# Two-layer sequence mixer on eight cores: the last modulation rows are made in the ninth head and loaded in broadcast form, and the middle stage's loads and first products are issued in the last head

## Chip, cores and metric

The kernel runs on the 8 cores of one Trainium2 chip, one batch element on each core, with no traffic between cores. The metric is device microseconds of the slowest core. A core has TensorE (PE, matrix products into the eight PSUM banks), VectorE (DVE), ScalarE (ACT), GpSimd (POOL) and SyncE (SP). DMAs are issued here by SP (a hardware queue, q1) and POOL (a software queue, q0, which can cast on the way); both run on the same 16 DMA engines of the core.

## What is computed

Two layers over 2048 latent tokens and a prefix of 256 context tokens, width 1024, inner width 2048. Each layer normalises its input, scales and shifts it by rows made from the condition (modulation), runs a mixer, and adds the result times a gate row. Latent and context tokens have their own rows.

```
for i in range(2):
    shift, scale, gate = split(silu(c) @ ada_w[i] + ada_b[i], 3)
    shift_c, scale_c, gate_c = split(silu(c_ctx) @ ada_w[i] + ada_b[i], 3)
    h  = rms(x,   norm_g[i]) * (1 + scale)   + shift
    hc = rms(ctx, norm_g[i]) * (1 + scale_c) + shift_c
    yc, y = hgrn2_mixer(...) if i == 0 else rglru_mixer(...)
    x, ctx = x + gate * y, ctx + gate_c * yc
return rms(x, final_norm_g)
```

Layer 0 is a gated linear recurrence with 16 heads of 128 channels, in both directions; layer 1 a linear recurrence over 16 groups of 128 channels, with a convolution of width 4 before it. The output product of layer 0 contracts over all 16 heads, so a token tile of it needs the outputs of every head.

## The kernel before

The text of each engine is a Python function that issues its instructions in a fixed order; the order between engines is made by semaphores (`wait_ge`) that are counted up by the instructions.

**Prologue.** The first two thirds of layer 0's modulation rows, normalising of 18 tiles of 128 tokens (2 of context, 16 latent), and their transposes `hT0`.

**Heads** (`pe_heads`, `act_heads`, `dve_heads`, `pool_heads`, `sp_heads`). The loop index `s` runs from -1 to 15. Step `s` holds the projections of head `s + 1` (`pe_proj`, 20 units `t`) and the recurrence of head `s`: transposes of keys (`pe_kt`), scores (`pe_scores`, masked by VectorE in `dve_mask`), products for the chunk states (`pe_M`, updated by VectorE in `dve_states`, scaled by GpSimd in `pool_states`), output products (`pe_out_block`), and per output block a sum of squares (`pe_ss`), its square root (`act_rstd`) and a readout (`dve_readout`). The last step, `s` = 15, has no projections. In the first eight steps one more slice of the modulation weights is loaded and multiplied (`load_wm`, `pe_wm`, `dve_wm`), and SyncE stores the resulting two rows to `mrow` in HBM; until that store has landed, ScalarE's logarithm of the next head (`act_ln`, line 1153), which writes the same memory, waits. Outputs of heads 0 to 13 go to HBM (`o0`), those of heads 14 and 15 stay in `GO`.

**The last rows** (`sp_mod_rows`, `dve_rows`, `pe_rows`, `act_rows`). At the start of step 15, when VectorE has made the last queries and keys, SyncE issues ten small loads: the products from `mrow` and the biases and norm weights, as rows on two partitions. VectorE adds and multiplies them (lines 1416 to 1420), between its first state updates and its second mask. TensorE copies each of 16 half rows to all 128 partitions by a product with a selector (line 696), in four blocks of four at `t` = 7, 11, 15 and 19 of step 15, and ScalarE evicts them (line 1057) to `gate0`, `gs1`, `sh1`, `gate1`, `fng`.

**Output weights.** GpSimd loads `wo0` (8 MB of float32, cast to bf16 on the way) at the end of step 14 (`load_wo0`). Behind the states of step 15 its queue has one slice of `wo1` to cast from HBM to HBM (`cast_wo1`) and the first weights of layer 1 (`pool_first`).

**Middle stage** (`sp_mid`, `pe_mid`, `dve_mid`, `act_mid`). For each of 18 token tiles: SyncE loads the stored head outputs `ot0` and the residual `x0` (four buffers), TensorE makes two products of 512 columns over 16 heads (line 615), VectorE applies the gate and adds (lines 1435, 1437), ScalarE makes the norm's factor, VectorE applies it (lines 1445, 1449), TensorE transposes the tile two tiles later (line 627), ScalarE evicts it to `hT1`. SyncE begins when all output products of head 15 and all broadcast products are done (lines 335, 336), TensorE when all rows are evicted (line 595). After it a barrier, layer 1 (`*_rg`) and the final output stage.

## Time and profile before

| | us |
|---|---|
| median of 3 runs (lowest, highest) | 2216.06 (2086.45, 2220.74) |
| the profiled execution | 2075.58 |
| its span, slowest core (all cores) | 2074.0 (2063.9 to 2074.0) |
| TensorE busy | 1640.6 |
| VectorE busy | 1517.8 |
| ScalarE busy | 1371.4 |
| GpSimd busy | 390.1 |

The span is the time from the first to the last instruction of a core; the profiled execution's own time includes what lies around it. The three other runs were not profiled. All microseconds in the text count from the start of the profiled core's span. The heads end, and the middle stage begins, around 1200, and layer 1 begins at about 1354. A share of busy time is a mean over stages with different limits.

### The profile page before, as it was taken

What the parts mean: (1) busy time and instruction counts of PE and PEld (TensorE: products, weight loads), DVE (VectorE), ACT (ScalarE), POOL (GpSimd) and SP (SyncE); (2) the same over time, 40 slices, a digit from 0 to 9 for tenths busy, and PEclk for the clock granted to TensorE, in tenths of its full rate; (3) what the DMA queues carried; (4) which work ended last, traced back from release to release, by engine and by line L of the source; (5) the groups of instructions that cost most, each with busy time, mean ns of one, the idle gap of its engine ahead of it and who ended that gap; (6) DMA issues with size and microseconds to landing.
All of it is one profiled execution on the core that took longest, in us unless ns stands there. A gap on an engine that the chain in (4) does not pass through costs nothing.

```text
span 2074.0 us, 34675 instructions; the slowest of 8 cores (2063.9 to 2074.0 us)
## 1 busy us (share of the span) xinstructions
PE 1640.6 (79%) x10341; PEld 870.7 (42%) x10496; DVE 1517.8 (73%) x1958; ACT 1371.4 (66%) x1727; POOL 390.1 (19%) x732
## 2 busy tenths in 40 slices
PE   2768888988889888889883879977868777776787
PEld 0335555645555455555542434432323232222333
DVE  2837677676786777777766346638999999998787
ACT  2745667666676677676664223349999999998822
POOL 1002122221222122222122200002232332313000
PEclk9789999999999999999996589988988989898889
DMA  9311331223412122221115066521323132314437
GB/s 191 106 21 32 58 69 32 43 53 59 68 32 47 29 38 49 38 42 21 25 38 88 2 147 201 187 26 18 44 31 51 21 51 31 46 21 131 113 93 217
DMA packets 121701, 135.42 MB, mean 65 GB/s; under 512 B 98064, under 2 KB 98192, under 8 KB 117418
## 3 DMA queue, kind: packets, MB, share of 16 engines
q0 software_dynamic: 42208, 54.53, 17.5%
q1 hardware_dynamic: 76240, 70.28, 11.8%
q10 hardware_dynamic: 3072, 8.39, 1.3%
q8 instruction: 90, 1.47, 0.3%
q14 instruction: 91, 0.75, 0.1%
HBM read 155.82 MB, written 36.08 MB: 93 GB/s over the span
## 4 chain that ended last, share of the span: by engine, by line
PE 38%; issue 22%; DVE 18%; ACT 17%; DMA 2%; POOLq 2%; DVEq 1%; POOL 1%; ACTq 0%; SPq 0%
PE ps L717 17%; PE ps L615 6%; PE ps L634 5%; DVE arena L1740 3%; ACT arena L1153 2%; ACT L1123 2%; ACT arena L1322 2%; DVE arena L1575 2%; DVE arena L1662 2%; POOLq L434 2%; ACT arena L1325 2%; PE ps L696 1%; ACT arena L1159 1%; DVE arena L1541 1%; DVE arena L1584 1%
## 5 line engine op out<-in xcount | busy, mean ns | idle before, releaser
L717 PE MATMUL ps<-arena 128*128 128x512 bf16 (+1 forms) x2488 | 540.8, 369 | 60.2 <-ACT arena L1123 50.3
L717 PEld LDWEIGHTS ps<-arena 128*128 128x128 bf16 x2560 | 244.7, 100 | 306.4 <-issue 100.8
L482 POOL TENSOR_SCALAR arena<-arena,small 128x128 bf16<-128x128 f32 x544 | 191.7, 377 | 601.1 <-DVE arena L1500 349.7
L972 PE MATMUL ps<-arena 128*128 128x512 bf16 (+1 forms) x628 | 174.2, 395 | 57.4 <-ACT arena L1284 51.7
L913 PE MATMUL ps<-arena 128*128 128x512 bf16 (+1 forms) x630 | 154.8, 411 | 69.7 <-DVE arena L1667 65.8
L1132 ACT ACTIVATE arena<-ps 128x512 f32<-128x512 f32 (+1 forms) x160 | 86.7, 551 | 167.7 <-PE ps L717 167.2
L1284 ACT ACTIVATE arena<-ps,rgvh 128x512 f32<-128x512 f32 (+1 forms) x320 | 180.1, 654 | 10.5 <-PE ps L972 6.7
L1500 DVE SCALAR_TENSOR_TENSOR arena<-arena,small,ps 128x128 f32<-128x128 f32 x512 | 144.5, 341 | 52.0 <-PE ps L764 48.5
L732 PE MATMUL ps<-arena 128*128 128x256 bf16 x1152 | 144.4, 281 | 37.7 <-DVE arena L1508 37.6
L1516 DVE TENSOR_TENSOR arena<-ps,mask 128x512 bf16<-128x512 f32 x144 | 93.2, 683 | 103.4 <-PE ps L790 103.3
L615 PE MATMUL ps<-arena 128*128 128x512 bf16 x562 | 128.5, 385 | 11.1 <-DMA arena<-o 9.8
L732 PEld LDWEIGHTS ps<-arena 128*128 128x128 bf16 x1152 | 111.7, 100 | 60.6 <-issue 41.4
L913 PEld LDWEIGHTS ps<-arena 128*128 128x128 bf16 x640 | 68.3, 108 | 157.4 <-issue 112.4
L514 POOL TENSOR_TENSOR arena<-arena 128x2048 f32<-128x2048 f32 x14 | 63.4, 4531 | 364.5 <-DVE arena L1716 364.5
L949 PE MATMUL ps<-arena 128*128 128x512 bf16 x498 | 116.3, 385 | 18.7 <-ACT arena L1299 17.7
L972 PEld LDWEIGHTS ps<-arena 128*128 128x128 bf16 x640 | 53.0, 103 | 178.0 <-issue 169.2
L634 PE MATMUL ps<-arena 128*128 128x512 bf16 x502 | 115.0, 386 | 9.6 <-DVE arena L1468 6.9
L1662 DVE SCALAR_TENSOR_TENSOR arena<-ps,rgv,arena 128x2047 f32<-128x2047 f32 (+1 forms) x42 | 98.1, 2335 | 17.6 <-ACT arena L1243 17.6
L1740 DVE SCALAR_TENSOR_TENSOR arena<-arena 128x2304 f32<-128x2304 f32 x32 | 81.7, 2555 | 34.3 <-ACT arena L1325 34.3
L1734 DVE SCALAR_TENSOR_TENSOR arena<-arena 128x2304 f32<-128x2304 f32 x32 | 95.3, 3013 | 6.9 <-ACT arena L1284 6.9
L1539 DVE TENSOR_TENSOR_SCAN arena<-mk,arena 128x512 f32<-128x512 bf16 (+1 forms) x32 | 43.4, 1358 | 73.1 <-ACT arena L1153 73.1
L1575 DVE SCALAR_TENSOR_TENSOR arena<-arena,small 128x512 bf16<-128x512 f32 (+1 forms) x128 | 95.9, 810 | 0.0
(179 smaller groups left out, 3236.5 us busy)
## 6 DMA issues: line engine op xcount, KB each, us to landing
arena<-hgw POOLq DMA_DIRECT2D x16, 1024.0 KB, 9.9
arena<-adaw POOLq DMA_DIRECT2D x12, 1024.0 KB, 10.2
arena<-x SPq DMA_DIRECT2D x4, 2048.0 KB, 36.3
arena<-rgw POOLq DMA_DIRECT2D x32, 256.0 KB, 6.9
arena<-x SPq DMA_DIRECT2D x16, 512.0 KB, 5.4
x<-arena SPq DMA_DIRECT2D x16, 512.0 KB, 3.0
arena<-x SPq DMA_DIRECT2D x64, 128.0 KB, 3.9
out<-arena ACTq DMA_DIRECT2D x64, 128.0 KB, 2.9
```

The costliest lines, as they stand in the source:

```text
L482: e.tensor_scalar(out=Sbf[di][:, n, :], in0=Tst[di][(j - 1) % 4], scalar1=RV[d][:, n:n + 1], scalar2=1.0, op0=ALU.mult, op1=ALU.mult).then ...
L615: mm = e.matmul(pb[MB[k % 4]], lhsT=lhs, rhs=wo0[:, ec, half * 512:(half + 1) * 512], start=(ec == 0), stop=(ec == 15))
L634: mm = e.matmul(bk, lhsT=lhs, rhs=wo1[:, ec, half * 512:(half + 1) * 512], start=(ec == ecs[0] and ec in (0, 14)), stop=(ec == ecs[-1] and ...
L717: mm = e.matmul(pb[k % 2][:, 0:sz], lhsT=wq[:, kc, i * 128:(i + 1) * 128], rhs=hT0[:, kc, s0:s0 + sz], start=(kc == 0), stop=(kc == 7))
L732: mm = e.matmul(pb[2][:, cc * 256:(cc + 1) * 256], lhsT=hT0[:, kc, n * 128:(n + 1) * 128], rhs=wv[:, kc, :], start=(kc == 0), stop=(kc == 7))
L913: mm = e.matmul(XL[:, s0:s0 + sz], lhsT=wx[c % 2][:, kc, :], rhs=hT1[:, kc, s0:s0 + sz], start=(kc == 0), stop=(kc == 7))
L972: mm = e.matmul(PU[u % 3][:, 0:sz], lhsT=axb[hh % 2][:, (axi * 2 + d) * 2 + ic, ao * 128:(ao + 1) * 128], rhs=xcb[hh % 2][:, ic, s0:s0 + s ...
L1284: e.activation(out=dst[:, s0:s0 + sz], in_=PU[u % 3][:, 0:sz], func=AF.Tanh, bias=rgvh[:, c, 2 * axi + d:2 * axi + d + 1], scale=0.5).then ...
L1500: e.scalar_tensor_tensor(out=t, in0=Tst[di][(j - 1) % 4], scalar=RV[d][:, n:n + 1], in1=src, op0=ALU.mult, op1=ALU.add).then_inc(v_T, 1)
L1575: e.scalar_tensor_tensor(out=Q[:, half], in0=q4[:, half], scalar=nc1v[:, h:h + 1], in1=e1[:, g], op0=ALU.mult, op1=ALU.mult).then_inc(v_Q, 1)
L1662: mm = e.scalar_tensor_tensor(out=xc[:, 256 + lo:NT + hi], in0=XL[:, 256 + lo + sh:NT + hi + sh], scalar=cw, in1=xc[:, 256 + lo:NT + hi], ...
L1740: e.scalar_tensor_tensor(out=RT[i % 2], in0=RA[i % 3], scalar=1.0, in1=RT[i % 2], op0=ALU.add, op1=ALU.mult).then_inc(r_v, 1)
```

## The change

The sums and products that make the rows move from step 15 to step 8. They are now done in a layout of 128 partitions by 64 elements (four rows of 1024, two kinds of token, 16 elements to a partition), and SyncE stores the finished rows to a new tensor `frow` in HBM; ScalarE's logarithm of head 9 waits for that. At the start of step 15 SyncE issues eight loads, each of which reads one row of 1024 and writes it to all 128 partitions. The products with the selector and their evictions are gone. SyncE's middle stage begins when the last state product of head 15 is done, with its fourth tile held until the output products are done. TensorE makes the first 14 of 16 parts of the first four products before it waits for the last readouts. GpSimd no longer waits for the broadcast products.

```diff
--- before.py
+++ after.py
...
@@ -178,9 +179,9 @@
         gs1, sh1 = [None, None], [None, None]
         gs1[0], sh1[0], gs1[1], sh1[1] = [A.f32(1024) for _ in range(4)]
         gate0 = [A.f32(1024) for _ in range(2)]
-        mr1, mr0, adb1, adb0, fgr = A.f32(3072), A.f32(1024), A.f32(3072), A.f32(1024), A.f32(1024)
-        A.at(8192)
-        ngr = A.f32(1024)
+        mrows = lu[1][:, 0:64].rearrange("p (a c) -> p a c", c=16)
+        adbs = lu[1][:, 64:128].rearrange("p (a c) -> p a c", c=16)
+        ngs = lu[1][:, 128:144]
         A.at(22272)
         x0 = [A.f32(1024) for _ in range(4)]
         xn = A.f32(1024)
...
@@ -296,18 +297,35 @@
                 e.dma_start(out=xall[1 + g], in_=x_d.rearrange("(g j p) d -> g p j d", p=128, j=4)[g]).then_inc(ld_x[1 + g], 16)
 
         def sp_mod_rows(e):
+            e.wait_ge(v_K, 8 * 9)
+            e.wait_ge(v_Q, 8 * 9)
+            e.wait_ge(v_ex, 8 * 9)
+            e.wait_ge(st_wm, 16 * 8)
+            for r in range(2):
+                ps = slice(64 * r, 64 * r + 64)
+                e.dma_start(out=mrows[ps, 0:3, :], in_=mrow_d[1][r].rearrange("(a q c) -> q a c", q=64, c=16)).then_inc(ld_mr, 16)
+                e.dma_start(out=mrows[ps, 3, :], in_=mrow_d[0][r, 2048:3072].rearrange("(q c) -> q c", c=16)).then_inc(ld_mr, 16)
+                e.dma_start(out=adbs[ps, 0:3, :], in_=rows_d[0, ROW_ADAB[1]:ROW_ADAB[1] + 3072].rearrange("(a q c) -> q a c", q=64, c=16)).then_inc(ld_mr, 16)
+                e.dma_start(out=adbs[ps, 3, :], in_=rows_d[0, ROW_ADAB[0] + 2048:ROW_ADAB[0] + 3072].rearrange("(q c) -> q c", c=16)).then_inc(ld_mr, 16)
+                e.dma_start(out=ngs[ps, :], in_=rows_d[0, ROW_NG[1]:ROW_NG[1] + 1024].rearrange("(q c) -> q c", c=16)).then_inc(ld_mr, 16)
+            e.wait_ge(f_add, 1)
+            e.wait_ge(f_gs, 1)
+            for r in range(2):
+                e.dma_start(out=frow_d[:, r].rearrange("a (q c) -> q a c", c=16), in_=mrows[64 * r:64 * r + 64]).then_inc(st_fr, 16)
+
+        def sp_fin_rows(e):
             e.wait_ge(v_K, 8 * NH)
             e.wait_ge(v_Q, 8 * NH)
             e.wait_ge(v_ex, 8 * NH)
             e.wait_ge(p_v, 72)
-            e.wait_ge(st_wm, 16 * 8)
-            e.dma_start(out=mr1[0:2, :], in_=mrow_d[1]).then_inc(ld_mr, 16)
-            e.dma_start(out=mr0[0:2, :], in_=mrow_d[0][:, 2048:3072]).then_inc(ld_mr, 16)
-            for r in range(2):
-                e.dma_start(out=adb1[r:r + 1, :], in_=rows_d[:, ROW_ADAB[1]:ROW_ADAB[1] + 3072]).then_inc(ld_mr, 16)
-                e.dma_start(out=adb0[r:r + 1, :], in_=rows_d[:, ROW_ADAB[0] + 2048:ROW_ADAB[0] + 3072]).then_inc(ld_mr, 16)
-                e.dma_start(out=ngr[r:r + 1, :], in_=rows_d[:, ROW_NG[1]:ROW_NG[1] + 1024]).then_inc(ld_mr, 16)
-                e.dma_start(out=fgr[r:r + 1, :], in_=rows_d[:, ROW_FNG:ROW_FNG + 1024]).then_inc(ld_mr, 16)
+            e.wait_ge(p_pj, 20 * NH)
+            e.wait_ge(st_fr, 32)
+            rows = [(frow_d[3, 1:2], gate0[1]), (frow_d[3, 0:1], gate0[0])]
+            for r in (1, 0):
+                rows += [(frow_d[1, r:r + 1], gs1[r]), (frow_d[0, r:r + 1], sh1[r])]
+            rows += [(frow_d[2, 0:1], gate1), (rows_d[:, ROW_FNG:ROW_FNG + 1024], fng)]
+            for src, dst in rows:
+                e.dma_start(out=dst, in_=src[0].partition_broadcast(128)).then_inc(ld_fin, 16)
 
         def o_out(h):
             return QQ[h % 2][:, 0, :] if h < NH - 2 else GO[h % 2]
@@ -318,8 +336,10 @@
                     L, nb = MODQ[h]
                     e.wait_ge(v_wm, h + 1)
                     e.dma_start(out=mrow_d[L][:, nb * 512:(nb + 1) * 512], in_=stage_m[0:2, :]).then_inc(st_wm, 16)
+                if h == 8:
+                    sp_mod_rows(e)
                 if h == NH - 1:
-                    sp_mod_rows(e)
+                    sp_fin_rows(e)
                 for b, blk in enumerate(BO):
                     if h >= NH - 2:
                         break
@@ -332,9 +352,11 @@
                 e.wait_ge(st_O[i][1], 48 * 7)
 
         def sp_mid(e):
-            e.wait_ge(p_o, 5 * NH)
-            e.wait_ge(f_bc, 16)
+            e.wait_ge(p_M, 9 * NH)
+            e.wait_ge(p_o, 5 * (NH - 1))
             for j in range(18):
+                if j == 3:
+                    e.wait_ge(p_o, 5 * NH)
                 if j >= 4:
                     e.wait_ge(q_mm, 2 * (j - 4) + 2)
                 e.dma_start(out=ot0[j % 4], in_=o0_d[j][:, 0:14]).then_inc(ld_oa[j % 4], 16)
@@ -519,7 +541,8 @@
             e.tensor_tensor(out=RO[c % 3], in0=RO[c % 3], in1=RG[(2 * c + 1) % 4][:, 256:NT], op=ALU.mult).then_inc(r_gt, 1)
 
         def pool_first(e):
-            e.wait_ge(f_bc, 16)
+            e.wait_ge(v_Q, 8 * NH)
+            e.wait_ge(v_K, 8 * NH)
             load_wx(e, 0)
             load_wx(e, 1)
             load_wg(e, 0)
@@ -591,30 +614,36 @@
                     e.wait_ge(n_ev, 4 * (k // 4) + 4)
                     pe_proj(e, 0, k // 4, k % 4)
 
+        def pe_mid_part(e, j, half, ecs):
+            k = 2 * j + half
+            for ec in ecs:
+                lhs = ot0[j % 4][:, ec, :] if ec < 14 else GO[ec % 2][:, j * 128:(j + 1) * 128]
+                mm = e.matmul(pb[MB[k % 4]], lhsT=lhs, rhs=wo0[:, ec, half * 512:(half + 1) * 512],
+                              start=(ec == 0), stop=(ec == 15))
+            return mm
+
         def pe_mid(e):
-            e.wait_ge(f_ev, 16)
             e.wait_ge(v_v, 72)
+            e.wait_ge(v_wm, 8)
+            e.wait_ge(ld_wo0, 32)
+            for k in range(4):
+                if k % 2 == 0:
+                    e.wait_ge(ld_oa[k // 2], 16)
+                if k == 1:
+                    e.wait_ge(a_rl, 5 * NH - 2)
+                if k == 3:
+                    e.wait_ge(a_rl, 5 * NH - 1)
+                    e.wait_ge(v_ro, 5 * NH - 1)
+                pe_mid_part(e, k // 2, k % 2, range(14))
+            e.wait_ge(v_O, 5 * NH)
+            for k in range(4):
+                pe_mid_part(e, k // 2, k % 2, range(14, 16)).then_inc(q_mm, 1)
             for j in range(20):
-                if j < 18:
+                if 2 <= j < 18:
                     e.wait_ge(ld_oa[j % 4], 16 * (j // 4 + 1))
                     for half in range(2):
-                        k = 2 * j + half
-                        if k >= 4:
-                            e.wait_ge(q_gt, k - 3)
-                        elif k == 1:
-                            e.wait_ge(v_wm, 8)
-                            e.wait_ge(a_rl, 5 * NH)
-                        elif k == 3:
-                            e.wait_ge(v_ro, 5 * NH)
-                        if k == 0:
-                            e.wait_ge(ld_wo0, 32)
-                        for ec in range(16):
-                            if k == 0 and ec >= 14:
-                                e.wait_ge(v_O, 5 * (ec + 1))
-                            lhs = ot0[j % 4][:, ec, :] if ec < 14 else GO[ec % 2][:, j * 128:(j + 1) * 128]
-                            mm = e.matmul(pb[MB[k % 4]], lhsT=lhs, rhs=wo0[:, ec, half * 512:(half + 1) * 512],
-                                          start=(ec == 0), stop=(ec == 15))
-                        mm.then_inc(q_mm, 1)
+                        e.wait_ge(q_gt, 2 * j + half - 3)
+                        pe_mid_part(e, j, half, range(16)).then_inc(q_mm, 1)
                 if j >= 2:
                     t = j - 2
                     bk = pb[4 + t % 4].bitcast(BF16)
@@ -674,27 +703,6 @@
             for kc in range(8):
                 mm = e.matmul(pb[2][0:2, :], lhsT=sc2b_t[:, kc::8], rhs=wmod[:, kc, :], start=(kc == 0), stop=(kc == 7))
             mm.then_inc(p_wm, 1)
-
-        def fin_rows():
-            rows = []
-            for src, c0, dst in ((mr0, 0, gate0), (mr1, 1024, gs1), (mr1, 0, sh1)):
-                for r in range(2):
-                    rows.append((src, c0, r, dst[r]))
-            rows.append((mr1, 2048, 0, gate1))
-            rows.append((fgr, 0, 0, fng))
-            return [(src, c0 + hf_ * 512, r, dst[:, hf_ * 512:(hf_ + 1) * 512]) for src, c0, r, dst in rows for hf_ in range(2)]
-
-        def pe_rows(e, b):
-            for k in range(4 * b, 4 * b + 4):
-                src, c0, r, _ = fin_rows()[k]
-                if k == 0:
-                    e.wait_ge(a_rl, 5 * (NH - 1))
-                    e.wait_ge(f_gs, 1)
-                    e.wait_ge(ld_mr, 160)
-                if k >= 2:
-                    e.wait_ge(f_ev, k - 1)
-                e.matmul(pb[k % 2][:, :], lhsT=sel[:, r * 128:(r + 1) * 128], rhs=src[0:2, c0:c0 + 512],
-                         start=True, stop=True).then_inc(f_bc, 1)
 
         def v_units(s):
             if s < 0:
@@ -838,7 +846,8 @@
                 if h < NH - 1:
                     e.wait_ge(a_ev, 20 * (h + 1) + 19 + b)
                 else:
-                    e.wait_ge(f_ev, 16)
+                    e.wait_ge(a_ev, 20 * NH)
+                    e.wait_ge(a_rl, 5 * (NH - 1))
             elif b == 2:
                 e.wait_ge(a_rl, 5 * h + 1)
             elif b == 4:
@@ -869,8 +878,6 @@
                         pe_vu(e, s, vu, 1)
                     if t == 17 and ha < 8:
                         pe_wm(e, ha)
-                    if t % 4 == 3 and t >= 7 and ha == NH - 1:
-                        pe_rows(e, t // 4 - 1)
                 if ha < 0:
                     for g, u in vu:
                         pe_v(e, g, u, 0)
@@ -1047,15 +1054,6 @@
                 if j >= 6:
                     act_evict(e, 0, (j - 6) // 4, (j - 6) % 4)
 
-        def act_rows(e, b):
-            for k in range(4 * b, 4 * b + 4):
-                e.wait_ge(f_bc, k + 1)
-                if k == 0:
-                    e.wait_ge(v_Q, 8 * NH)
-                    e.wait_ge(v_K, 8 * NH)
-                    e.wait_ge(p_v, 72)
-                e.copy(out=fin_rows()[k][3], in_=pb[k % 2][:, :]).then_inc(f_ev, 1)
-
         def act_mid(e):
             for j in range(20):
                 if j < 18:
@@ -1146,6 +1144,8 @@
             if 0 < h < 9 and u == 1:
                 e.wait_ge(st_wm, 16 * h)
                 e.wait_ge(p_wm, h)
+            if h == 9 and u == 1:
+                e.wait_ge(st_fr, 32)
             if h == 0 and u == 0:
                 e.wait_ge(n_hb, 18)
             if h > 0:
@@ -1209,8 +1209,6 @@
                         act_exp(e, hp, 0)
                     if t in KT_AT:
                         act_kt(e, ha, KT_AT.index(t))
-                    if t % 4 == 3 and t >= 7 and ha == NH - 1:
-                        act_rows(e, t // 4 - 1)
                 if ha < 0:
                     act_ln(e, hp, 0)
                     act_ln(e, hp, 1)
@@ -1413,14 +1411,12 @@
 
         def dve_rows(e):
             e.wait_ge(ld_mr, 160)
-            e.tensor_tensor(out=mr0[0:2, :], in0=mr0[0:2, :], in1=adb0[0:2, :], op=ALU.add)
-            e.tensor_tensor(out=mr1[0:2, :], in0=mr1[0:2, :], in1=adb1[0:2, :], op=ALU.add).then_inc(f_add, 1)
+            e.tensor_tensor(out=mrows, in0=mrows, in1=adbs, op=ALU.add).then_inc(f_add, 1)
             e.wait_ge(f_add, 1)
-            e.scalar_tensor_tensor(out=mr1[0:2, 1024:2048], in0=mr1[0:2, 1024:2048], scalar=1.0, in1=ngr[0:2, :],
-                                   op0=ALU.add, op1=ALU.mult).then_inc(f_gs, 1)
+            e.scalar_tensor_tensor(out=mrows[:, 1, :], in0=mrows[:, 1, :], scalar=1.0, in1=ngs, op0=ALU.add, op1=ALU.mult).then_inc(f_gs, 1)
 
         def dve_mid(e):
-            e.wait_ge(f_ev, 16)
+            e.wait_ge(ld_fin, 128)
             for j in range(19):
                 if j < 18:
                     g0 = gate0[1] if j < 2 else gate0[0]
@@ -1614,8 +1610,6 @@
                 if hp < NH:
                     dve_scan(e, hp, 0)
                     dve_ends(e, hp, 0)
-                else:
-                    dve_rows(e)
                 dve_vu(e, vu, 0)
                 dve_mask(e, ha, 1)
                 dve_states(e, ha, range(2, 4))
@@ -1628,6 +1622,8 @@
                 dve_states(e, ha, range(6, 8))
                 if ha < 8:
                     dve_wm(e, ha)
+                elif ha == 8:
+                    dve_rows(e)
                 dve_mask(e, ha, 4)
                 dve_states(e, ha, range(8, 9))
                 dve_vu(e, vu, 2)
```

(`ld_fin` counts the broadcast loads, `st_fr` the two stores of rows.)

## Rows read from the trace of the kernel before

**Rows 1.** chain of waits, 1085 to 1215: start us, duration us, engine and line

```profile
1124.19 18.52 DMA arena<-rows
...
1148.86 7.16 PE ps L696 x8
...
1195.37 12.54 DMA arena<-o
```

**Rows 2.** timeline of VectorE, 1120 to 1260: start us, us, line, tiles, [idle before <- releaser]

```profile
1125.18 1.28 DVE L1516 TENSOR_TENSOR arena<-ps,mask 128x512 bf16<-128x512 f32 x2
...
1201.93 0.69 DVE L1596 TENSOR_TENSOR arena<-arena 128x512 bf16<-128x512 f32 x1 [0.17 <-DVE arena L1592]
```

**Rows 3.** timeline of TensorE, 1120 to 1250

```profile
1199.06 0.38 PE L846 MATMUL ps<-arena,ones_bf 128*128 128x512 bf16 x1 [1.53 <-ACT arena L1178]
1208.15 23.74 PE L615 MATMUL ps<-arena 128*128 128x512 bf16 x94 [8.72 <-DMA arena<-o]
```

**Rows 4.** timelines of SyncE (first row) and GpSimd, 1080 to 1460

```profile
1121.51 0.24 SPq L304 DMA_DIRECT2D arena<-mrow  x1
...
1189.64 0.38 POOL L482 TENSOR_SCALAR arena<-arena,small 128x128 bf16<-128x128 f32 x1 [0.22 <-DVE arena L1500]
1190.06 0.57 POOL L454 DMA_DIRECT2D wo1b<-rgwo  x1
```

**Rows 5.** groups of instructions, 1124 to 1215: busy us, mean ns of one, idle before

```profile
L482 POOL TENSOR_SCALAR arena<-arena,small 128x128 bf16<-128x128 f32 x34 | 12.0, 377 | 64.0 <-DVE arena L1500 50.8 <-DVE arena L1496 13.2
...
L1500 DVE SCALAR_TENSOR_TENSOR arena<-arena,small,ps 128x128 f32<-128x128 f32 x32 | 9.1, 344 | 13.4 <-PE ps L764 13.1 <-DVE arena L1500 0.2
...
L1516 DVE TENSOR_TENSOR arena<-ps,mask 128x512 bf16<-128x512 f32 x9 | 5.8, 683 | 16.1 <-PE ps L790 16.1
```

**Rows 6.** DMA queues, 1125 to 1141: packets, MB, share of 16 engines

```profile
q0 software_dynamic: 185, 2.54, 93.1%
```

**Rows 7.** DMA queues, 15 to 35, the prologue

```profile
q0 software_dynamic: 353, 2.63, 78.3%
q1 hardware_dynamic: 353, 1.37, 22.4%
```

**Rows 8.** DMA queues, 1199 to 1203

```profile
q0 software_dynamic: 1169, 0.43, 102.8%
q1 hardware_dynamic: 70, 0.25, 19.2%
```

**Rows 9.** DMA packets by size, all queues, 1190 to 1204

```profile
DMA packets 3384, 1.68 MB, mean 120 GB/s; under 512 B 3087, under 2 KB 3087, under 8 KB 3383
```

**Rows 10.** DMA queues, 1203 to 1209

```profile
q1 hardware_dynamic: 370, 1.26, 66.4%
```

**Rows 11.** DMA queues, 1208 to 1216

```profile
q1 hardware_dynamic: 742, 2.53, 84.5%
```

**Rows 12.** groups of VectorE in the middle stage, 1208.1 to 1353.9

```profile
L1435 DVE TENSOR_TENSOR arena<-ps,arena 128x512 f32<-128x512 f32 x36 | 24.8, 688 | 49.5 <-PE ps L615 49.5
L1445 DVE SCALAR_TENSOR_TENSOR arena<-arena,small 128x1024 f32<-128x1024 f32 x18 | 23.0, 1279 | 0.1
```

**Rows 13.** waits of TensorE, 1208.1 to 1354: total us, times, longest

```profile
PE ps L615 <- DMA arena<-o: 9.8, 2, 8.7
```

**Rows 14.** timeline of VectorE in the ninth head, 655 to 760

```profile
725.92 2.15 DVE L1500 SCALAR_TENSOR_TENSOR arena<-arena,small,ps 128x128 f32<-128x128 f32 x8
...
738.24 0.18 DVE L1551 TENSOR_TENSOR small<-arena 128x10 f32<-128x10 f32 x1
```

**Rows 15.** timelines of SyncE and ScalarE, eighth head (two rows), ninth (one)

```profile
663.40 0.25 SPq L320 DMA_DIRECT2D mrow<-arena  x1
...
665.09 1.28 ACT L1153 ACT_TABLE_LOAD   x1 [0.24 <-ACT arena L1127]
...
728.38 1.28 ACT L1153 ACT_TABLE_LOAD   x1
```

**Rows 16.** timeline of GpSimd, 655 to 760

```profile
729.87 0.58 POOL L459 DMA_DIRECT2D arena<-hgw  x1
```

3 lines of the change are left out of this document (2 added, 1 removed).

## The prediction

> **What bounds the kernel now.** I read the chain of waits first, from the end of the last head to the middle stage. It stands for 18.5 us on the DMA of the modulation rows, then on four blocks of four broadcast products of some 7.1 us each (the first is shown), and after the head for 12.5 us on the first tile of stored head outputs, all in one line [rows 1]. VectorE's timeline bounds it from its side: the first mask of the last head starts at 1125.18, the last readout ends at 1202.6 [rows 2]. TensorE has its last product of the head at 1199.4 and starts the middle stage at 1208.15, after 8.7 us of waiting for the tile [rows 3]. GpSimd makes the last scaled state at 1190.0 and only then issues its own loads; SyncE issued the row loads at 1121.51 [rows 4]. So 1124 to 1208 is a serial stretch, and nothing behind it depends on anything but its end.
>
> **The change, part by part. (1) The last head without the rows.** VectorE keeps 9 masks (5.8 us) and 32 state updates (9.1 us); the first two states, copies, I price like the updates, 0.6 us [rows 5]. From 1125.18 that is 15.5 us, so 1140.7. TensorE's transposes, scores and state products lie between them, GpSimd's 34 scalings (12.0 us) run beside them [rows 5]. With the last hand-over I take 1141.6 for the last scaled state. Before, 1190.0: **48.4 us earlier**. Below, 1139.5 (GpSimd alone); above, 1146, if every mask waits half a microsecond for its product. The 16 products, 16 ScalarE copies and three long VectorE row operations are all inside this. Output products and readouts (12.6 us before, 1190.0 to 1202.6) stay; with one microsecond of allowance TensorE is free at 1152.5 and the readouts are done at 1155.
>
> **(2) What is late next: the tile, behind the broadcast rows.** SyncE now issues, at 1121.5, eight loads of 128 rows of 4 KB (4.2 MB in place of 0.06 MB), 64 rows for each of 16 DMA engines, and the first tile comes behind them on the same queue; its issue at 1139.5, when the last state product is read in, doesn't help it. GpSimd's output weights, cast in flight, hold the engines at that time: 185 packets in 16 us [rows 6]. How do two queues share an engine? In the prologue, with cast loads and rows of x both waiting, the counts are 353 and 353 in 20 us: one to one [rows 7]. Against the tiny packets of the next stage's weights it is 1169 to 70, 17 to one [rows 8], and those loads are what GpSimd issues as soon as its states are done [rows 4], now at 1141.7, with packets two microseconds later. Their number is 3087 under 512 B [rows 9]. A row of 4 KB alone costs 0.17 us of an engine (84.5% of 8 us by 16 engines over 742 packets is 0.146 us, for 3.4 KB) [rows 11].
>
> I lay them out on the clock. From 1125 the weights need 16 us and, with one row to each of 185 packets (11.6 per engine), 2 us more: they end at 1143, with 185 rows landed. One microsecond alone: 285. The store of one cast slice of the last weights, 128 packets, about 3.4 us one to one: 1147.4 and 413. The tiny packets: 3072 at 1169 in 4 us are 10.5 us, and bring 181 rows: 1158 and 594. Then the last GpSimd load beside the rows, as between 1203 and 1209, where the hardware queue moved 1.26 MB in 6 us (307 rows) [rows 10]: 1164 and 901. Left are 123 rows and the tile, 0.96 MB at 2.53 MB in 8 us [rows 11], 3.0 us. **The first tile lands at about 1167.5**, TensorE starts there instead of at 1208.15: **40.6 us gained**, not 54. The cover for the rows themselves (nobody needs them before the first gate) is the tile's own lateness. From both sides: the floor is TensorE itself (1153); the ceiling, if the rows get one packet in 17 during all of it and the engines one after another, 1176.
>
> By the Trainium skill (DMA: Bandwidth & Descriptors, Queues, rings and completion order) an engine changes queues only after a whole packet of typically 9 to 17 descriptors; eight neighbouring rows could then pass in one turn. That is rival A, worked out below from rows. Neither count of rows 7 looks like it, but the profile's records need not be its packets.
>
> **(3) The middle stage.** The stage is TensorE's and keeps its length. New is that the first four products end together: gate, add, gate, add take 4 x 0.69 us with gaps a tile, normalising 1.3 and 1.2 [rows 12]. The first of them is complete some 16 us after the start (58 products at 23.74/94 us [rows 3] are 14.7, and the earliest are the slowest), and VectorE then needs 3.0, 3.0, 2.6 and 3.0 us until the third tile is added, which is what lets SyncE refill the first buffer: 27.6 us after the start. Before, VectorE was never behind, and the same point came 1.4 us (a gate and an addition) after TensorE's 96th product, at 25.6. The one later wait for a tile, 9.8 - 8.7 = 1.1 us [rows 13], becomes 3: **1.9 us lost** (0 to 4).
>
> **(4) The ninth head.** Ten loads of short runs go out at its start, a whole head ahead of their use. Two VectorE operations, 128x64 and 128x16 (nearest: 0.18 us for 128x10), follow the state updates that end at 728.1 [rows 14]: done at 728.6. SyncE then issues two stores, 0.25 us each, and ScalarE's logarithm, which started its table load at 728.38, waits for them. The nearest store of rows went out at 663.40 and the same table load followed at 665.09, so 1.7 us [rows 15]; mine have 256 runs of 64 B each, so I take 2.7 us: 729.1 to 731.8, **3.4 us**, on the chain (logarithm, scans, readouts, next queries and keys). Below 1.9 (the plain 1.7 us); above 9, if the runs of 64 B alternate with the weight load that GpSimd issues at 729.87 [rows 16]. Behind the waiting ScalarE stand its squares and so the readouts; SyncE's next stores wait for that head's readouts anyway. The Trainium skill (same page, Specifications) has transfers under 512 B done as read-modify-write, which speaks for the upper side; no row here shows a 64 B store.
>
> **Sum:** 40.6 - 1.9 - 3.4 = 35.3 us. The span falls from 2074.0 to 2038.7, the profiled execution from 2075.58 to **2040 us**. The median of the three runs shown, 2216.06, lies 140 us above the profiled execution and their lowest, 2086.45, 11 us; my number is set against the profiled execution.
>
> **Rivals. A: rows pass in groups.** If the eight rows that one load gives an engine go in one turn, 64 rows need 8 turns of 1.38 us (16 x 16 / 185) and 11 us of their own: 1147. The weights end at 1152, the tile before that, and TensorE starts at 1153.5: 54.7 - 5.3 = 49.4 us, 2026 us. For it: the engines have the capacity (370 packets beside a cast load in 6 us, rows 10). Against: 353 to 353. **B: more waits than I count.** The ninth head at its upper bound (5 us more), the tile at 1175: 13 us worse, 2053. For it: the first tile before took 12.5 us against only part of this load [rows 1]. **C, the other side: 128 reads of one 4 KB row.** All 1024 row packets read from eight rows of 4 KB; if such reads queue behind each other, each packet costs more. It decides where the start passes 1202.8 (1208.15 less 5.3): (1202.8 - 1.4 - 1125) / 64 = 1.2 us per packet. At a packet of the cast weights' 1.38 us [rows 6], 88 us, with 14 us of GpSimd's loads between: 1228.7, 26 us slower, 2101; above 1.6 us it is over 2% slower. No load of before reads one place 128 times; against it, seven times the ordinary price is much. **D: the change doesn't do what it says**, products during the last head: in my forecast that already holds, since the tile comes 12 us after the readouts; the gain is the rows' own stretch only.
>
> **Chances.** Forecast (2033 to 2047) 0.49, A (2024 to 2033) 0.24, B (2047 to 2066) 0.18, C and anything like it 0.09, of which 0.05 beyond 2% slower. The range is A to B, 2024 to 2066. 2%, about what a measurement of this kernel tells from no change, is 2034 and 2117: faster takes A and a tenth from the forecast's early side, 0.33; within 2%, 0.62; slower, 0.05.
>
> **What would show it.** (1) The last scaled state 14 to 16 us after the first; if later, VectorE was not the bound. (2) TensorE idle for about 12 us between the last head and its first output product, ended by the DMA of the stored outputs; row packets one to one with the weights' packets from 1125 to 1143. If it starts within 2 us of the head, A is right. (3) A wait of some 3 us for the fifth tile. (4) The ninth head 2 to 5 us longer between its last eviction and its first scan, released by the DMA to the new rows. Wrong as a whole if the stretch from 1125 to the first product isn't between 28 and 51 us (83 before).

## The result, and the profile after

The changed kernel takes **2051.54 us** in the median of 4 runs (2048.58 to 2055.42); the kernel before, run beside it, 2151.26 (2073.84 to 2220.74, 4 runs). The comparison leaves out runs that the chip disturbed, which is why neither 2151 nor the 2216.06 of the runs shown earlier is its base: the ratio is **0.9858**, with a 95% interval of 0.9832 to 0.9885. On the 2075.58 us of the profiled execution that is 29.5 us less (24 to 35); I forecast 35.3 less. The profiled execution of the changed kernel takes 2048.58, where I had 2040.

```profile
span 2047.0 us, 34734 instructions; the slowest of 8 cores (2033.4 to 2047.0 us)
```

The slowest core lost 27.0 us (2074.0 to 2047.0), the mean of the eight cores 29.3. I read the stages as means of all eight cores, from the timelines of one profiled execution each, because a core reaches the logarithm of index 8 up to 10.7 us later than another (662.3 to 673.0 in the changed kernel), in code that no kernel here changes. In the table *intervals* are the times between the starts of the last scalar logarithm (`act_ln`, second part) of loop indices 8 and 9, and of 9 and 10; the head of index 9 has the new wait ahead of its logarithm, which ScalarE makes while the ninth head's recurrence ends. *Mask* is the last head's first mask; *start* the first output product, *stage* the time from it to the first product of layer 1.

| mean of 8 cores, us | span | intervals | mask at | last state | readouts | start | stage | rest |
|---|---|---|---|---|---|---|---|---|
| before | 2068.8 | 63.1, 61.7 | 1124.4 | +64.2 | +76.4 | +79.7 | 143.8 | 720.9 |
| changed | 2039.5 | 66.9, 65.9 | 1132.0 | +15.9 | +29.0 | +41.5 | 144.3 | 721.7 |

So the stretch from the mask to the start gave 38.2 us, the stage took 0.5, layer 1 0.8, and everything ahead of the mask 7.6: 29.3 in all. Of the 7.6, the two intervals are 8.0.

**The last head and the tile.** The chain of waits of the changed kernel's core 5 (start us, us, what), where before stood the rows' DMA and the broadcast products [rows 1]:

```profile
1152.80 29.24 DMA arena<-o
...
1182.18 14.90 PE ps L621 x58
1197.17 0.70 DVE arena L1431
...
1205.63 0.61 PE ps L656 x8
1206.23 6.91 PE ps L621 x32
1213.14 0.45 PE ps L656 x8
1213.59 6.91 PE ps L621 x32
```

The rows are gone from the chain. One DMA, the first tile, is 29.24 us of it, from its issue to its landing, and from the fourth tile on the stage is TensorE alone: 6.91 us of products and 0.45 of transposes for each tile, with no wait between. TensorE's timeline over the same place, to be laid beside [rows 3], and SyncE's:

```profile
1164.90 0.38 PE L855 MATMUL ps<-arena,ones_bf 128*128 128x512 bf16 x1 [1.53 <-ACT arena L1178]
1182.18 23.08 PE L621 MATMUL ps<-arena 128*128 128x512 bf16 x96 [16.90 <-DMA arena<-o]
```

```profile
1135.49 3.59 SPq L328 DMA_DIRECT2D arena<-frow  x7
1139.12 0.53 SPq L328 DMA_DIRECT2D arena<-rows  x1
1152.80 0.32 SPq L362 DMA_DIRECT2D arena<-o  x1
...
1208.66 0.38 SPq L362 DMA_DIRECT2D arena<-o  x1
```

TensorE idles 16.9 us between the head and the stage on this core, 15.8 in the mean of eight (11.8 to 18.8), for the tile that was issued 13.7 us after the last of eight broadcast loads. From the last readout, which VectorE makes after TensorE's last product, to the start it is 12.5 us in the mean (41.5 less 29.0). The DMA queues say what they did meanwhile (packets, MB, share of 16 engines), from 1144 to 1148 and from 1180 to 1184 (the mask of this core is at 1139.1):

```profile
q0 software_dynamic: 32, 0.52, 75.7%
q1 hardware_dynamic: 32, 0.13, 21.2%
```

```profile
q1 hardware_dynamic: 340, 1.17, 86.5%
q0 software_dynamic: 340, 0.08, 23.8%
```

The two queues move packet for packet, 32 to 32 beside GpSimd's weight packets of 16 KB, where the rows get only 0.13 MB in 4 us, and 340 to 340 beside the tiny packets.

**The ninth head.** ScalarE (first two rows) and TensorE (last two) of the changed kernel:

```profile
734.12 0.39 ACT L1125 ACTIVATE arena<-ps 128x256 bf16<-128x256 f32 x1 [0.64 <-PE ps L725]
737.64 1.28 ACT L1153 ACT_TABLE_LOAD   x1 [3.13 <-DMA frow<-arena]
```

```profile
742.19 0.38 PE L855 MATMUL ps<-arena,ones_bf 128*128 128x512 bf16 x1 [3.69 <-ACT arena L1178]
...
758.87 9.30 PE L725 MATMUL ps<-arena 128*128 128x512 bf16 x32 [4.51 <-ACT arena L1121]
```

and the same two places of the kernel before, also core 5:

```profile
732.04 0.38 ACT L1127 ACTIVATE arena<-ps 128x256 bf16<-128x256 f32 x1 [0.64 <-PE ps L717]
732.56 1.28 ACT L1153 ACT_TABLE_LOAD   x1
```

```profile
752.11 7.07 PE L717 MATMUL ps<-arena 128*128 128x512 bf16 x32 [1.16 <-ACT arena L1123]
```

The logarithm waits 3.13 us for the store of the finished rows, as forecast. Then comes what I didn't forecast. TensorE idles 3.69 us, and 4.51 us some 16 us later (1.16 before), and the 32 products behind the second gap take 9.30 us instead of 7.07. In the changed kernel's windows (length, busy PE, PEld, DVE, ACT, POOL, then the granted clock, DMA share, GB/s):

```profile
742.00:746.00 4.00, 3.81 (x31) 3.07 (x32) 4.00 (x4) 3.53 (x7) 0.00 (x0) 0.62 0.77 152
...
754.00:759.00 5.00, 0.49 (x3) 0.14 (x2) 5.00 (x8) 4.79 (x9) 0.00 (x0) 0.76 0.01 2
759.00:764.00 5.00, 5.00 (x14) 1.76 (x13) 3.23 (x6) 0.81 (x2) 0.00 (x0) 0.56 0.22 52
```

The granted clock stands at 0.62 and 0.56 behind the gaps, mostly the lower of the two levels, 1.2 of 2.4 GHz. From the logarithm's start to the end of the 32 products it is 25.3 us before (733.86 to 759.18) and 29.2 after (738.93 to 768.17): 2.2 us of the 3.9 are the slower products. The other 1.7 lie ahead of them, from the first gap on; no run takes them apart.

### The profile page after: what moved, and what is told of

Read it like the earlier page. It is cut to its first block, busy times and chain, and to the rows that moved or that the text cites. A ratio compares the mean times of both kernels' runs of the same rounds, so it can differ in the third digit from the quotient of the medians.

```text
span 2047.0 us, 34734 instructions; the slowest of 8 cores (2033.4 to 2047.0 us)
## 1 busy us (share of the span) xinstructions
PE 1643.4 (80%) x10464; PEld 865.4 (42%) x10464; DVE 1511.4 (74%) x1957; ACT 1363.9 (67%) x1711; POOL 388.9 (19%) x732
## 4 chain that ended last, share of the span: by engine, by line
PE 37%; issue 22%; ACT 18%; DVE 18%; DMA 2%; POOLq 2%; POOL 1%; DVEq 1%; ACTq 0%; SPq 0%
PE ps L725 18%; PE ps L621 6%; PE ps L663 5%; DVE arena L1736 4%; ACT arena L1153 2%; DVE arena L1571 2%; ACT L1121 2%; ACT arena L1320 2%; DVE arena L1658 2%; ACT arena L1323 2%; POOLq L456 2%; ACT arena L1159 2%; DMA arena<-o 1%; ACT arena L1160 1%; DVE arena L1496 1%
## 5 line engine op out<-in xcount | busy, mean ns | idle before, releaser
L725 PE MATMUL ps<-arena 128*128 128x512 bf16 (+1 forms) x2560 | 558.6, 371 | 51.2 <-ACT arena L1121 49.4
L979 PE MATMUL ps<-arena 128*128 128x512 bf16 (+1 forms) x640 | 176.7, 396 | 55.8 <-ACT arena L1282 50.7
L920 PE MATMUL ps<-arena 128*128 128x512 bf16 (+1 forms) x640 | 156.6, 413 | 67.5 <-DVE arena L1663 64.5
L1282 ACT ACTIVATE arena<-ps,rgvh 128x512 f32<-128x512 f32 (+1 forms) x320 | 180.3, 657 | 10.7 <-PE ps L979 7.0
L740 PE MATMUL ps<-arena 128*128 128x256 bf16 x1152 | 146.9, 284 | 36.4 <-DVE arena L1504 36.4
L1496 DVE SCALAR_TENSOR_TENSOR arena<-arena,small,ps 128x128 f32<-128x128 f32 x512 | 144.4, 342 | 38.5 <-PE ps L772 35.2
L621 PE MATMUL ps<-arena 128*128 128x512 bf16 x576 | 129.1, 384 | 16.9 <-DMA arena<-o 16.9
L536 POOL TENSOR_TENSOR arena<-arena 128x2048 f32<-128x2048 f32 x14 | 63.4, 4532 | 364.2 <-DVE arena L1712 364.2
L1736 DVE SCALAR_TENSOR_TENSOR arena<-arena 128x2304 f32<-128x2304 f32 x32 | 81.8, 2555 | 35.3 <-ACT arena L1323 35.3
## 6 DMA issues: line engine op xcount, KB each, us to landing
arena<-x SPq DMA_DIRECT2D x4, 2048.0 KB, 35.3
```

The costliest lines, as they stand in the source:

```text
L621: mm = e.matmul(pb[MB[k % 4]], lhsT=lhs, rhs=wo0[:, ec, half * 512:(half + 1) * 512], start=(ec == 0), stop=(ec == 15))
L725: mm = e.matmul(pb[k % 2][:, 0:sz], lhsT=wq[:, kc, i * 128:(i + 1) * 128], rhs=hT0[:, kc, s0:s0 + sz], start=(kc == 0), stop=(kc == 7))
L740: mm = e.matmul(pb[2][:, cc * 256:(cc + 1) * 256], lhsT=hT0[:, kc, n * 128:(n + 1) * 128], rhs=wv[:, kc, :], start=(kc == 0), stop=(kc == 7))
L920: mm = e.matmul(XL[:, s0:s0 + sz], lhsT=wx[c % 2][:, kc, :], rhs=hT1[:, kc, s0:s0 + sz], start=(kc == 0), stop=(kc == 7))
L979: mm = e.matmul(PU[u % 3][:, 0:sz], lhsT=axb[hh % 2][:, (axi * 2 + d) * 2 + ic, ao * 128:(ao + 1) * 128], rhs=xcb[hh % 2][:, ic, s0:s0 + s ...
L1282: e.activation(out=dst[:, s0:s0 + sz], in_=PU[u % 3][:, 0:sz], func=AF.Tanh, bias=rgvh[:, c, 2 * axi + d:2 * axi + d + 1], scale=0.5).then ...
```

## The experiments

All are edits of the changed kernel. The kernel before ran beside e1 to e4 at 2083.71 in the median (7 runs), beside e5 to e8 at 2075.78 (one run), and beside e9 and b1 to b3 at 2082.49 (7 runs). e2 and e4 to e9 have one to three runs each and no ratio; of them I read stages only. "Start" and the other columns are those of the table above. Two executions of the same code can differ by some 6 us in the mean span (2037.8 to 2042.7 in the changed kernel, 2031.5 to 2037.6 in e1), and the logarithm of index 8, which none of the edits touches, starts between 664.6 and 670.7 in the mean. So the stages decide. They have a spread too, in runs whose edit lies elsewhere: the start is 41.0 to 42.9 (changed, e2, e7, e8, e9), the stage 143.6 to 144.3 (changed, e2, e9), the first interval 65.7 to 66.9 and the second 65.1 to 65.9.

| mean of 8 cores, us | span | intervals | mask at | start | first gate | stage | end after mask | rest |
|---|---|---|---|---|---|---|---|---|
| changed | 2039.5 | 66.9, 65.9 | 1132.0 | +41.5 | +15.2 | 144.3 | 185.8 | 721.7 |
| e1 own memory | 2037.3 | 63.3, 61.6 | 1125.7 | +43.2 | +15.0 | 145.4 | 188.6 | 723.0 |
| e2 filler, misplaced | 2045.0 | 66.5, 70.1 | 1135.9 | +42.9 | +14.8 | 143.9 | 186.8 | 722.3 |
| e9 filler in the gap | 2041.6 | 65.7, 63.4 | 1130.0 | +42.2 | +14.5 | 143.6 | 185.8 | 725.8 |
| e3 tiles first | 2042.5 | 66.3, 65.1 | 1135.0 | +25.8 | +21.9 | 158.6 | 184.4 | 723.1 |
| e4 distinct rows | 2029.5 | 66.3, 65.2 | 1128.9 | +35.2 | +14.5 | 144.2 | 179.4 | 721.2 |
| e5 GpSimd late | 2045.5 | 66.9, 65.5 | 1136.5 | +40.3 | +14.9 | 145.5 | 185.8 | 723.2 |
| e6 tiles issued late | 2043.5 | 66.9, 65.8 | 1134.7 | +42.3 | +14.6 | 144.5 | 186.8 | 722.0 |
| e7 old product order | 2038.9 | 66.5, 65.7 | 1130.9 | +41.0 | +6.1 | 144.4 | 185.4 | 722.6 |
| e8 filler before the tile | 2040.9 | 66.6, 65.7 | 1133.3 | +41.5 | +14.6 | 144.0 | 185.5 | 722.1 |
| b1 rows by use | 2027.5 | 66.9, 65.4 | 1131.0 | +28.1 | +14.2 | 146.9 | 175.0 | 721.5 |
| b2 = b1 + own memory | 2025.6 | 62.5, 62.1 | 1124.5 | +28.2 | +14.5 | 148.8 | 177.0 | 724.1 |
| b3 = b2 + 16 copies | 2022.1 | 63.1, 61.9 | 1123.2 | +27.7 | +14.7 | 148.5 | 176.2 | 722.7 |

(First gate counts from the start.)

### e1: the rows' working memory apart from the logarithm's

```diff
-        sel = T("sel", [2, 256], F32)
+        sel_t = T("sel", [128, 256], F32)
+        sel = sel_t[0:2, :]
-        mrows = lu[1][:, 0:64].rearrange...
+        mrows = sel_t[:, 0:64].rearrange...     (adbs, ngs likewise)
-            if h == 9 and u == 1:
-                e.wait_ge(st_fr, 32)
```

> The changed kernel, but the rows are made in memory of their own (that of the selector, which is free after the prologue), so that ScalarE's logarithm for the tenth head no longer waits for the two stores. The two VectorE operations, the loads and the stores stay. Between two of these logarithms (second token unit) the changed kernel took 66.7 us over the ninth head and 66.0 us over the tenth, mean of the cores; the kernel before took 63.6 and 61.4. Theory (the wait of 3.1 us costs again, because TensorE falls idle behind it and its granted clock drops for the tenth head's first products): both go back, 63.6 to 64.2 and 61.4 to 61.8, the whole kernel 7 us shorter. Rival 1 (the wait costs itself only): the ninth goes back, the tenth stays near 65. Rival 2 (the small loads of short runs disturb the head): neither goes back.

The intervals are back at 63.3 and 61.6, 7.9 us shorter in all (the expectation has 63.6, 61.4, 66.7 and 66.0 where the traces give 63.1, 61.7, 66.9 and 65.9), and on ScalarE nothing stands between the eviction and the table load (core 5):

```profile
730.38 0.38 ACT L1126 ACTIVATE arena<-ps 128x256 bf16<-128x256 f32 x1 [0.64 <-PE ps L726]
730.89 1.28 ACT L1152 ACT_TABLE_LOAD   x1
```

So both losses, that of the wait and that of the head behind it, come from this one wait. The whole kernel doesn't show 7.9: the ratio to the kernel before is 0.9829 (0.977 to 0.9887) against 0.9858, the mean span 2.2 us less. In this execution the end of the stage came 2.8 us later after the mask, layer 1 took 1.3 more, and the heads ahead of index 8 1.6 more; whether the first of these belongs to the edit isn't settled. Over all executions behind the two ratios the mean span is 2035.5 (three) against 2039.7 (four), 4.2 less.

### e2 and e9: products of no use in the tenth head's gap

Twenty products of 512 columns into a free bank, whose result nobody reads; in e2 behind TensorE's wait for the eviction, in e9 ahead of it. The edit is e9's; e2 has the same four lines behind the wait.

```diff
         def pe_proj(e, h, bi, i):
...
+            if h == 10 and bi == 0 and i == 2:
+                e.wait_ge(v_v, 50)
+                for n in range(20):
+                    e.matmul(pb[2][:, :], lhsT=hT0[:, n % 8, 0:128], rhs=hT0[:, n % 8, 0:512], start=True, stop=True)
             if k >= 2:
                 e.wait_ge(a_ev, k - 1)
```

> The changed kernel with 20 extra products of 512 columns, whose result nobody reads, issued by TensorE at the start of the tenth head, where it stood idle for 4.5 us. The wait for the stores stays. Theory of the clock: the ninth head keeps its 66.7 us between logarithms, the tenth comes down from 66.0 to 63 or less, with no stretch at 0.56 of the clock behind the idle time. Rival (the tenth head is long only because its inputs come late): the tenth stays at 66 or more.

> Twenty extra products of 512 columns, whose result nobody reads, stand before the wait at which TensorE idles in the tenth head (4.5 us in the changed kernel), and no longer behind it as in the run before it of that idea. Theory (half of the second loss is the clock that falls in this gap): the 32 projections that follow take 7.1 us instead of 9.3 at a granted clock of 1.00, and the interval from the ninth to the tenth head's logarithm falls from 65.9 to 63.5 to 64.3 us as a mean over the cores; the interval before it stays at 66 to 67. Rival (the loss is the late logarithm alone, passed on): 65.9 stays whatever the projections cost. Whole kernel about 2 us shorter, less than one look can tell.

TensorE of e2, then of e9 (core 5 both; the first row of each is the filler):

```profile
750.24 6.16 PE L727 MATMUL ps<-arena 128*128 128x512 bf16 x20 [4.58 <-ACT arena L1125]
756.24 7.07 PE L729 MATMUL ps<-arena 128*128 128x512 bf16 x32
```

```profile
748.83 4.48 PE L723 MATMUL ps<-arena 128*128 128x512 bf16 x20
753.38 7.07 PE L729 MATMUL ps<-arena 128*128 128x512 bf16 x32
```

e2 missed its own aim: the gap of 4.58 us stays ahead of the filler, the filler itself takes the slow stretch (6.16 us where e9's takes 4.48), and the interval grows from 65.9 to 70.1. In e9 the filler stands in the gap, the 32 projections take 7.07 us as in the kernel before, and the interval falls to 63.4. That is 2.5 us for doing useless work (1.7 to 2.5 against the 65.1 to 65.9 of the runs that share this code), and it shows the clock as one part of the second loss. The 1.7 us that remain against 61.7 are as many as core 5 lost ahead of the second gap, which no run took away by itself.

### e3: two tiles ahead of the rows

```diff
-                if h == NH - 1:
-                    sp_fin_rows(e)
...
+            for j in range(2):
+                e.dma_start(out=ot0[j], in_=o0_d[j][:, 0:14]).then_inc(ld_oa[j], 16)
+            sp_fin_rows(e)
...
```

> The changed kernel with the order of SyncE's loads turned: the stored outputs of the first two tiles are issued as soon as their memory is free, then the eight broadcast rows, then the rest. Theory (the tile is late only because it stands behind 4.2 MB of rows in one queue): TensorE starts the output products within 2 us of the end of the last head, 28 to 30 us after the head's first mask instead of 41.4; the first gate then comes 16 us later or when the rows have landed, whichever is later; the kernel is 8 to 13 us shorter. Rival 1 (the 16 engines are simply full until then, whatever the order): the start moves by less than 4 us. Rival 2 (the gain is given back, since the rows land late): the start moves by 13 us but the first gate by less than 4.

The start moves forward by 15.7 us, to 25.8 after the mask, and the products do begin in the last head. The stage becomes 14.3 us longer: its end moves by 1.4. The ratio is 0.9848 (0.98 to 0.9896), that of the changed kernel. Who waited (total us, times, longest), VectorE and TensorE of core 5:

```profile
DVE arena L1433 <- DMA arena<-ctx: 16.0, 1, 16.0
```

```profile
PE ps L623 <- DVE arena L1433: 7.0, 1, 7.0
```

The first gate of the stage now waits 16 us, and what comes last is its tile of x, which lies behind all the rows as the tile of head outputs did. The rows themselves are due at that gate as well. So the rows ahead of a needed transfer are the cause, whichever transfer it is.

### e4: 128 different rows instead of one read 128 times

Each of the eight loads reads 128 rows of x, so that modulation and gates have other numbers; sizes, queue and order are the same.

```diff
-                e.dma_start(out=dst, in_=src[0].partition_broadcast(128)).then_inc(ld_fin, 16)
+                e.dma_start(out=dst, in_=x_d[128 * k:128 * k + 128, :]).then_inc(ld_fin, 16)
```

> The changed kernel, but each of the eight broadcast loads reads 128 different rows of x in place of 128 times one row (modulation, gates and final norm weights are then other numbers). Same bytes, same packets, same queue. In the changed kernel a packet of a broadcast row took 0.23 to 0.31 us of an engine between 1164 and 1176, against 0.16 us for the tiles' packets behind them. Theory (reading one place 128 times is dear): packets of rows fall to 0.15 to 0.18 us and the first tile lands 4 to 8 us earlier. Rival (the price is that of alternating with the tiny packets of the other queue): nothing moves by more than 1 us.

The start moves forward by 6.3 us, the stage keeps its length. Queue q1 of the changed kernel, from 1148 to 1152, and of e4, from 1134 to 1138, both while GpSimd's weight packets come one to one beside them:

```profile
q1 hardware_dynamic: 32, 0.13, 27.1%
```

```profile
q1 hardware_dynamic: 34, 0.14, 12.8%
```

A packet takes 0.271 x 64 us / 32 = 0.54 us (0.42 in the window shown above, but 0.20 in the one before it, 1140 to 1144) against 0.128 x 64 / 34 = 0.24 (0.21 and 0.22 in its neighbours). One core's windows of some 32 packets scatter; from 2 to 14 us after the mask, all eight cores together, a packet takes 0.28 to 0.39 us in the changed kernel and 0.20 to 0.24 in e4. Later, with the weights gone, it is 0.775 x 64 / 214 = 0.23 to 0.31 us in the changed kernel (1164 to 1176) and 0.17 to 0.21 in e4 (1149 to 1161). Reading one row of 4 KB from all engines is dearer; rival C's mechanism exists, below the price at which it would decide. e4 also reads another tensor, and so do the copies of b3 below; no run tells the tensor from the number of readers.

### e5: GpSimd's next loads after the first tiles' products

```diff
             e.wait_ge(v_K, 8 * NH)
+            e.wait_ge(q_mm, 4)
             load_wx(e, 0)
```

> The changed kernel, but GpSimd issues its loads for the next layer (3088 packets, most of 256 B, and the gate weights) only after the fourth output product is complete. Theory (one packet of each queue in turn, so the tiny packets take about a fifth of the engines until the tile lands, and slow the row packets beside them): the first tile lands 5 to 8 us earlier, 34 to 37 us after the last head's first mask instead of 41.4. The prediction's sharing (17 tiny packets to one row) would have them hold the rows up for 10 us and more: 31 us or less after the mask. Rival (the engines are bound by the rows themselves): less than 2 us.

The start is 40.3 after the mask, 1.2 us earlier, little more than the spread of untouched runs, and the stage's end where it was. The tiny packets, to which my working gave 17 turns to one and 10.5 us, cost next to nothing.

### e6 to e8: the parts of the new middle stage one by one

e6 lets SyncE issue the tiles only when the last head's last state product is read (`p_o` 80 instead of 75); e7 gives the first four products their old order, the one of tile 0 closed before the next; e8 puts 32 products of no use ahead of the first tile's.

```diff
-            e.wait_ge(p_o, 5 * (NH - 1))                      (e6)
+            e.wait_ge(p_o, 5 * NH)
...
                 if k == 1:                                       (e7)
-                    e.wait_ge(a_rl, 5 * NH - 2)
+                    e.wait_ge(a_rl, 5 * NH)
...
                 pe_mid_part(e, k // 2, k % 2, range(14))
-            e.wait_ge(v_O, 5 * NH)
-            for k in range(4):
+                if k == 0:
+                    e.wait_ge(v_O, 5 * NH)
                 pe_mid_part(e, k // 2, k % 2, range(14, 16)).then_inc(q_mm, 1)
...
+            for n in range(32):                                (e8)
+                e.matmul(pb[2][:, :], lhsT=wo0[:, n % 16, 0:128], rhs=wo0[:, n % 16, 0:512], start=True, stop=True)
```

> The changed kernel, but SyncE issues the middle stage's loads only when all output products of the last head are done, as in the kernel before (some 7 us later). Theory (the tiles queue behind the rows anyway): the first output product starts within 0.5 us of where it starts in the changed kernel, 41.4 us after the first mask; the early loads are worth nothing as they stand. Rival (they bring the gain): the start moves by 5 us or more.

> The changed kernel, but TensorE makes each of the first four products whole, in the order of the kernel before, rather than 14 parts of each and then the last two. Theory (the readouts are done long before the tile lands, so the split has nothing to hide): the start stays at 41.4 us after the mask, the first gate comes some 8 us earlier (at 7 us after the start, not 15), and the length from the first output product to layer 1 changes by less than 1 us, because TensorE bounds that stage. Rival (the bunched gates cost the stage the 1.9 us that the prediction took): it becomes 1 to 2 us shorter.

> The changed kernel with 32 products of 512 columns, whose result nobody reads, while TensorE waits for the first tile (idle for 16.9 us). Theory of the clock: the granted clock, 0.50 in the idle stretch and 0.67 over the first 10 us of the stage, is at 1.0 when the stage starts or soon after, and the middle stage is 2 to 3.5 us shorter than 144.3. Rival (the filler ends too early and the clock falls again before the tile lands, or the stage is bound elsewhere): less than 1 us.

e6: the start at 42.3, 0.8 us later, which is within the spread; the early issue is worth little, since the tile waits behind the rows anyway. e7: the first gate comes 9.1 us earlier and the stage is 0.1 us longer, so the joint end of the first four products costs nothing. e8 came out 0.3 us shorter, not 2 to 3.5; its timeline says why. Core 5, then core 0 (filler, then the 96 products; both windows open inside the filler, whose 32 products run from 1162.02 to 1169.09 and from 1157.11 to 1165.85):

```profile
1164.83 4.26 PE L630 MATMUL ps<-arena 128*128 128x512 bf16 x19
1180.21 22.57 PE L621 MATMUL ps<-arena 128*128 128x512 bf16 x96 [11.12 <-DMA arena<-o]
```

```profile
1157.54 8.32 PE L630 MATMUL ps<-arena 128*128 128x512 bf16 x30
1168.08 20.88 PE L621 MATMUL ps<-arena 128*128 128x512 bf16 x96 [2.23 <-DMA arena<-o]
```

On core 5 TensorE idled another 11.12 us between filler and tile, and the products take 22.57 us against 23.08 without it. On core 0 the tile came 2.23 us behind the filler: 20.88 us, and the stage 141.9 long where the other seven average 144.3. In the changed kernel the 96 products take 22.3 to 25.0 us on the eight cores. The filler was mostly too early (TensorE idled 7.6 us behind it in the mean); about 2 us is what TensorE's idle time ahead of the stage costs, read from the one core on which the filler came late enough. The granted clock from 1182 to 1192 on core 5 of the changed kernel is 0.77, not the 0.67 of the expectation.

### b1 to b3: a better order

b1 loads the rows in the order of their use, three groups instead of one, each with a semaphore of its own:

```diff
-            e.wait_ge(ld_fin, 128)
+            e.wait_ge(st_fr, 32 + 48)                # three rows of tiles 0, 1, issued in the last head
             for j in range(19):
+                if j == 2:
+                    e.wait_ge(ld_mr, 160 + 48)       # three rows of the other tiles
...
+                if j == 2:                           # SyncE, behind the loads of tile 2
+                    sp_fin_rows(e, 1)
+                if j == 8:                           # gate1 and fng, for layer 1
+                    sp_fin_rows(e, 2)
```

b2 adds e1's memory. b3 adds, in the twelfth head, one DMA in DRAM that copies the 32 KB of rows 16 times, and lets eight partitions read each copy:

```diff
+                    e.dma_start(out=frep_d[:, :], in_=frow_d.rearrange("a b c -> (a b c)").partition_broadcast(16)).then_inc(f_add, 16)
...
+                e.dma_start(out=dst, in_=frep_d[:, o:o + 1024].unsqueeze(1).broadcast_to([16, 8, 1024])).then_inc([st_fr, ld_mr, ld_fin][g], 16)
```

> The broadcast rows of SP's queue are put in the order of their use: the three that tiles 0 and 1 need (1.6 MB) in the last head, the other three of the middle stage behind the loads of tile 2, the two of layer 1 behind those of tile 8; the first gate waits for three rows and the third tile for three more. Theory (the rows ahead of the tiles set the start, and behind a tile they hold up nothing that is due): first output product 28 to 32 us after the last head's first mask instead of 41.4, bound by the head's own end at 29; middle stage 144 to 147 long; end of the middle stage 173 to 178 us after the mask instead of 185.8; kernel 8 to 13 us shorter than the changed one. Rival (the volume of all loads up to the fifth tile sets the pace, as with the tiles first): start 26 to 30, length 153 to 159, end at 184, kernel the same within 3 us.

> The same order of the rows, and the working rows of the ninth head in memory of their own, so that the logarithm waits for no store. Theory: both gains add up: intervals of the ninth and tenth head 63.3 and 61.6 (together 7.9 less than in the changed kernel), end of the middle stage 173 to 178 us after the mask; kernel 15 to 20 us shorter than the changed one, mean span 2020 to 2025. Rival (with the own memory alone the middle stage came 2.8 us later after the mask than in the changed kernel, so cores that arrive earlier get their loads slower): mean span 2026 to 2030.

> As the run before it, and the modulation rows are first copied 16 times in DRAM (512 KB, in the twelfth head), so that eight partitions read each copy instead of 128 one. Theory of one row read 128 times being dear (distinct rows brought the first tile 6.3 us forward): the packets of the rows cost 0.16 to 0.20 us each instead of 0.23 to 0.31; with only three rows ahead of the tile 1 to 3 us earlier, at most down to the last head's end at 29 us; kernel 0 to 3 us shorter than without the copies. Rival (what mattered there was a row of another tensor, or 128 places instead of 16): packets stay at 0.23 to 0.31, no change.

| | median of its runs, us | ratio to before, 95% interval |
|---|---|---|
| b1 | 2043.97 (5 runs) | 0.9796 (0.9745 to 0.9846) |
| b2 | 2035.02 (4 runs) | 0.9750 (0.970 to 0.980) |
| b3 | 2029.94 (5 runs) | 0.9729 (0.9683 to 0.9776) |

b1 does what its theory says: start 28.1 us after the mask, within the last head's end at 29, stage 146.9, end at 175.0 instead of 185.8, mean span 12.0 us less in the profiled execution. Over the executions behind the ratios the mean span is 2039.7 for the changed kernel (four) and 2030.5 for b1 (four), 9.2 less; the intervals of their ratios overlap (0.9832 to 0.9885, 0.9745 to 0.9846), so it is the stages that tell b1 from the changed kernel. Its chain on core 5 shows what is late next:

```profile
1153.51 20.89 PE ps L629 x96
...
1177.80 5.63 DMA arena<-o
1183.67 7.08 PE ps L629 x32
```

The first 96 products take 20.89 us against 23.08, as TensorE comes from the head without idling on this core (on five of the eight it still idles 0.9 to 4.8 us, 2.2 in the mean of all). But tiles from the fifth on arrive a little late, behind the three rows that are issued after the third: the stage is 2.6 us longer. b2 brings the intervals to 62.5 and 62.1, 8.2 us less together, and lies between its theory and the rival: end at 177.0, mean span 2025.6. Over its four executions the mean span is 2022.6, 7.9 less than b1's, so here the own memory brings all that it takes from the intervals. Four waits for tiles are 7.9 us on its core 5:

```profile
PE ps L630 <- DMA arena<-o: 7.9, 4, 4.5
```

b3, issues with KB each and median us from issue to landing, b2's then b3's:

```profile
arena<-frow SPq DMA_DIRECT2D x6, 512.0 KB, 25.7
```

```profile
arena<-frep SPq DMA_DIRECT2D x6, 512.0 KB, 21.0
```

and TensorE of b3 at the seam on core 5, with no idle time at all (as on four of the eight cores; the others idle 3.5 to 4.3 us):

```profile
1145.57 0.58 PE L871 MATMUL ps<-arena,ones_bf 128*128 128x512 bf16 x1 [1.53 <-ACT arena L1192]
1146.17 22.21 PE L637 MATMUL ps<-arena 128*128 128x512 bf16 x96
```

The copies bring the rows 4.7 us sooner, and a packet beside the weights costs 0.24 us (36 packets at 13.3% of 64 us) where b2's costs 0.36 (32 at 17.9%). The kernel gains little from it (0.8 us on the end of the stage; the intervals of b2 and b3 overlap), because only three rows are left ahead of the tile. b3 has the lowest ratio here, **2.7% below the kernel before**, but isn't told apart from b2 (mean spans 2022.3 over three executions and 2022.6 over four). Both lie clearly below the changed kernel: the ratios are to the same kernel, and the intervals of 0.9750 and 0.9729 don't touch that of 0.9858.

## Why the prediction was wrong in size, point by point

**Step 1, the last head without the rows: right.** The last scaled state is 15.9 us after the mask (forecast 16.4, from 1125.2 to 1141.6), the readouts are done at 29.0 (forecast 29.8).

**Step 2, the tile: right in its result, wrong in two of its terms.** The forecast start was 42.3 us after the mask; it is 41.5 (43.1 on core 5). It follows the last readout by 12.5 us, as forecast (1167.5 less 1155). TensorE's own idle is 15.8, and the 12 of my second sign was the gap to the readouts; my own times give 15.0 (1167.5 less 1152.5). The weights and the rows alternate one to one, 32 to 32, as read from [rows 7]. But the tiny packets alternate one to one too, 214 to 214 and 340 to 340: the 17 to one of [rows 8] was no steady ratio. In its four microseconds the hardware queue moved 6, 13, 21 and 30 packets, the first of them 4 us after SyncE's issue at 1195.37, and 53 to 48 in the next; it was only starting. Why it started so slowly no run settles. The 10.5 us that I gave them are 1.2 (e5). In their place a row packet costs more than the 0.17 us I took, and that is 6.3 us (e4). Two errors of opposite sign, 9.3 us too many and 6.3 too few, so the sum held by luck as much as by reading (2.2 of the 3.0 between them are not taken apart). The gain itself came out 38.2, not 40.6, because I took the base from the slowest core, where the stretch was the longest of all eight, 83.0 us; the mean was 79.7, and 3.3 us of the forecast gain were never there for the mean (0.8 came back with the earlier tile).

**Rival A is out.** The Trainium skill (DMA: Bandwidth & Descriptors, Queues, rings and completion order) lets an engine drain a packet of typically 9 to 17 descriptors before it changes queues. By the counts, 32 to 32 with 16 KB against 4 KB each, which is two each for an engine in 4 us, rows didn't pass in groups of eight here, and the start came 15.8 us after TensorE's last product of the head, not 2.

**Step 3, the middle stage: the wait didn't come.** Forecast 1.9 us, measured 0.5. The fifth tile was issued 26.5 us after the start (1208.66 less 1182.18; forecast 27.6, before 25.9). It landed 4.3 us later, inside its due time of 31.2 us (1213.42). Before it had needed 6.4 us and was 1.07 late. The stage is TensorE's, 7.36 us a tile, and e7 shows that VectorE's later first gate isn't felt.

**Step 4, the ninth head: the step that failed.** Forecast 3.4 us; the wait measures 3.13, the first interval 3.8 more. The term missed is the head behind it: **another 4.2 us**. I priced the wait and named who stands behind it, but not what TensorE's idle time does to its clock, though the trace of before had the pattern: from 742 to 750 its granted clock is 0.79 and 0.78 behind an idle stretch of 2.36 us. e1 shows that the 7.9 us hang on this wait, e9 that some 2 of them (1.7 to 2.5) are the clock. The store of 64 B runs was no surprise: 2.0 us to landing. The Trainium skill (same page, Specifications) has read-modify-write under 512 B; the upper side of 9 us, for which that spoke, isn't seen.

**The sum.** 40.6 - 1.9 - 3.4 = 35.3 forecast. In the same terms it is 38.2 - 0.5 - 8.0 = 29.7, less 0.8 in layer 1, and 0.4 back in heads that nobody changed: 29.3. The missing 6.0 are 2.4 of step 2, 4.6 of step 4 and 0.4 of the rest, less 1.4 of step 3. **Rival B** had this place (the ninth head at its upper bound), though with another cause, and its 13 us were too many. **Rival C** is true as a mechanism, at 0.20 to 0.54 us a packet on core 5; it needed 1.2, or 1.0 with the 14 us of GpSimd's loads that its next figure counts and this one leaves out. **Rival D**, no products during the last head, holds: the first came 12.5 us after the last readout, the change's early issue is worth 0.8 us at most (e6), and e3 and b1 show that it was the rows in front that made it idle.

**What stays open.** Why the end of the stage came 2.8 us later in e1 and 2.0 later in b2 than in the same kernels without the own memory; and why single cores take 726 to 731 us for the rest where most take 719 to 721 (one of eight in the kernel before, two in the changed one, three in e1, four in b2; e9 had two near 739). No run tests either.

## What to carry to other kernels

A load in broadcast form takes compute off the engines but multiplies the bytes in its queue by 128: order such loads by when each is due, put the first needed tile between them, and give each group its own semaphore; here that was worth 9 to 12 us on top of the change (mean span of four executions, and of the profiled one), with no instruction saved. When a wait is added, price it twice: its length, and the idle time that it makes on TensorE, with the clock behind it; here 3.1 us became 8. If a size is settled from the slowest core, check the stretch on the others before the sum is written.

## What the runs showed of the hardware

- Two DMA queues with work shared the engines packet for packet, whatever the packets' sizes: 32 and 32 (16 KB against 4 KB), 214 and 214, 340 and 340 (4 KB and 3.5 KB against some 230 B). The queue with the small packets gets the small share of bytes, 0.13 of 0.65 MB in 4 us. Not so while a queue was starting: 1169 to 70 in the kernel before, falling from 430 to 6 in the first microsecond to 204 to 30 in the fourth.
- One row of 4 KB read by all engines cost 0.28 to 0.39 us a packet beside the weights as a mean of all cores (0.20, 0.42 and 0.54 in three windows of core 5) and 0.23 to 0.31 without them on core 5; distinct rows 0.20 to 0.24 and 0.17 to 0.21; sixteen copies 0.20 to 0.25 beside the weights on core 5.
- After idle stretches of 3.7 and 4.5 us TensorE's granted clock was 0.62 and 0.56 in the windows that followed, and 32 products took 9.30 us instead of 7.07. Twenty useless products in the gap kept them at 7.07.
